# Expert blocks of a mixture-of-experts layer: order of the up columns, and how weight rows are laid on partitions

**Profiler page.** The page is one execution under the profiler, slowest core; times in us unless marked ns, Lnnn a source line. Parts: engine busy times, 40 slices in busy tenths (PEclk is TensorE's granted clock), DMA queues, the critical chain, the costliest instruction groups (busy, mean ns, idle before and its releaser), DMA issues.

```text
span 2648.6 us, 29173 instructions
## 1 busy us (share of the span) xinstructions
PE 2383.1 (90%) x11127; PEld 1971.8 (74%) x11127; DVE 1612.6 (61%) x1407; ACT 1216.0 (46%) x896; POOL 203.4 (8%) x191
## 2 busy tenths in 40 slices
PE   4999999999998999999639999999999999999970
PEld 3888888888887788888527777787777777877760
DVE  6466635713332245432557877877777778877758
ACT  3222122122221233211327777777676777777652
POOL 1000010000000100200430000000000000000005
PEclk9999999999999999999869999999999999999995
DMA  8352753743333444792359899999999999999954
GB/s 278 118 131 89 155 128 104 152 129 99 99 102 96 162 135 170 266 316 96 142 174 359 347 351 363 369 342 342 343 342 340 364 355 389 348 341 348 360 206 176
DMA packets 247690, 630.83 MB, mean 238 GB/s; under 512 B 25053, under 2 KB 115333, under 8 KB 241445
## 3 DMA queue, kind: packets, MB, share of 16 engines
q1 hardware_dynamic: 219332, 528.05, 54.6%
q0 software_dynamic: 15776, 66.42, 9.1%
q10 hardware_dynamic: 12512, 35.40, 3.6%
HBM read 573.51 MB, written 56.31 MB: 238 GB/s over the span
## 4 chain that ended last, share of the span: by engine, by line
PE 81%; DVE 13%; issue 3%; ACT 2%; DMA 1%; POOL 0%; DVEq 0%; ACTq 0%; SPq 0%; POOLq 0%
PE dn L1578 9%; PE dn L1580 9%; PE dn L1579 9%; PE dn L116 9%; PE dn L118 9%; PE dn L117 9%; PE ex L116 6%; PE ex L117 6%; PE ex L118 6%; DVE mlo L1019 1%; ACT mhi L727 1%; DVE wlo L1014 1%; PE ex L1578 1%; PE ex L1579 1%; PE ex L1580 1%
## 5 line engine op out<-in xcount | busy, mean ns | idle before, releaser
L1019 DVE TENSOR_TENSOR mlo<-raw,mhi 128x2048 fp32r<-128x2048 f32 x380 | 859.2, 2290 | 258.3 <-ACT mhi L727 256.2
L727 ACT ACTIVATE mhi<-raw 128x2048 fp32r<-128x2048 f32 x384 | 728.9, 1917 | 304.5 <-PE ex L118 163.5
L1014 DVE TENSOR_TENSOR wlo<-raw,whi 128x2048 fp32r<-128x2048 f32 x104 | 238.4, 2292 | 652.2 <-ACT whi L721 649.3
L721 ACT ACTIVATE whi<-raw 128x2048 fp32r<-128x2048 f32 x104 | 199.1, 1916 | 825.3 <-PE dn L1580 672.9
L1578 PE MATMUL dn<-xT_hi,whi 128*128 128x512 f32 x1024 | 400.9, 392 | 6.5 <-DVE xT_lo L1052 3.3
L1580 PE MATMUL dn<-xT_hi,wlo 128*128 128x512 f32 x1024 | 399.2, 390 | 0.0
L1579 PE MATMUL dn<-xT_lo,whi 128*128 128x512 f32 x1024 | 399.0, 390 | 0.0
L116 PE MATMUL dn<-mhi,xg_hi 128*128 128x512 f32 x1024 | 398.5, 389 | 0.3 <-DVE xg_lo L1512 0.3
L118 PE MATMUL dn<-mlo,xg_hi 128*128 128x512 f32 x1024 | 398.5, 389 | 0.0
L117 PE MATMUL dn<-mhi,xg_lo 128*128 128x512 f32 x1024 | 398.3, 389 | 0.0
L116 PE MATMUL ex<-mhi,h_hi 128*128 128x512 f32 x512 | 218.3, 426 | 45.1 <-DVE h_lo L1527 45.1
(11 more groups left out here) (364 smaller groups left out, 2465.2 us busy)
## 6 DMA issues: line engine op xcount, KB each, us to landing
raw<-in_w_gate SPq DMA_DIRECT2D x128, 1024.0 KB, 8.0
raw<-in_w_up SPq DMA_DIRECT2D x128, 1024.0 KB, 7.1
raw<-in_w_down SPq DMA_DIRECT2D x128, 1024.0 KB, 8.7
raw<-in_w_in SPq DMA_DIRECT2D x64, 1024.0 KB, 5.8
raw<-in_w_glu SPq DMA_DIRECT2D x16, 1024.0 KB, 5.4
raw<-in_w_o SPq DMA_DIRECT2D x16, 1024.0 KB, 9.0
sg_d<-sgst ACTq DMA_DIRECT2D x32, 256.0 KB, 2.8
raw<-in_w_out_a SPq DMA_DIRECT2D x8, 1024.0 KB, 5.7
```

Source lines behind the costliest of these rows:

```text
L721: act.activation(whi[:, s % RD, :], raw[:, s, :], ACT.Copy).then_inc(s_hi, 1)
L727: act.activation(mhi[:, i % RM, :], expert_raw(i % RAWM), ACT.Copy).then_inc(s_hi, 1)
L1014: tt(wlo[:, s % RD, :], raw[:, s, :], whi[:, s % RD, :].bitcast(F32), ALU.subtract).then_inc(s_lo, 1)
L1019: tt(mlo[:, i % RM, :], expert_raw(i % RAWM), mhi[:, i % RM, :].bitcast(F32), ALU.subtract)\
```

**Starting point.**

| | before |
|---|---|
| median of 3 runs | 2650.15 us (2649.38 to 2650.29) |
| the profiled execution: time, span | 2650.32 us, 2648.6 us |
| TensorE matmuls busy | 2383.1 us (90%) |
| VectorE busy | 1612.6 us (61%) |
| ScalarE busy | 1216.0 us (46%) |
| roundings of expert pieces to `mhi` on ScalarE | 384, mean 1917 ns |
| subtractions to `mlo` on VectorE | 380 recorded, mean 2290 ns |
| matmuls with gate and up weights, each of three lines | 1024, mean 389 ns |
| matmuls with down weights, each of three lines | 512, mean 414 to 426 ns |

**Reference program.**

```python
def expert_block(args):
    xblk, e = args                       # 128 rows of 2048
    hid = jax.nn.silu(xblk @ w_gate[e]) * (xblk @ w_up[e])   # weights 2048 x 1024
    return hid @ w_down[e]               # weights 1024 x 2048

yb = lax.map(expert_block, (xb, block_expert)).reshape(n_rows, d)
```

**Patch.** The last three up pieces (13, 14, 15) are used in two passes: columns 0 to 511 of all three first, then columns 512 to 1023. The product, transpose and split of the first 512 columns stand between the matmuls of the second pass, and those of the second 512 columns between the first down pieces. A down piece is now 128 whole rows of 2048 instead of 256 rows of 1024 columns, so each piece needs one of the eight 128-row parts of the hidden matrix, and writes all four `ex` banks. A gate or up piece has rows 2p and 2p+1 on partition p, and the transposes of the token rows take every second column of `xg` to match. Both halves of a block's result leave after its last down piece; before, half 0 left after piece 19. The second half of the next block's rows goes to banks `dn[:, 2:4]`. The diff, cut to its core:

```diff
@@ -449,19 +450,22 @@
             def expert_piece(i, e):
                 if i < 16:
-                    w, k, c = (w_gate, w_up)[i // 8], 2 * (i % 8), 0
+                    w, k, nk = (w_gate, w_up)[i // 8], 2 * (i % 8), 2
                 else:
-                    w, k, c = w_down, 2 * ((i - 16) % 4), (i - 16) // 4 * 1024
+                    w, k, nk = w_down, i - 16, 1
                 rows = w[0].rearrange("e k n -> (e k) n")
                 row = e * w.shape[2] + k * P
                 if not isinstance(row, int):
                     row = sp.snap(row)
-                return rows[bass.ds(row, 2 * P), c:c + 1024].rearrange("(k p) n -> p k n", p=P)
+                if i < 16:
+                    return rows[bass.ds(row, 2 * P), :].rearrange("(p k) n -> p k n", k=2)
+                return rows[bass.ds(row, P), :].rearrange("(k p) n -> p k n", p=P)
             def load_expert(i, e):
                 s = i % RAWM
-                sp.dma_start(expert_raw(s).rearrange("p (k n) -> p k n", k=2), expert_piece(i % PB, e))\
+                nk = 2 if i % PB < 16 else 1
+                sp.dma_start(expert_raw(s).rearrange("p (k n) -> p k n", k=nk), expert_piece(i % PB, e))\
                   .then_inc(s_rawm[s], 16)
             for i in range(RAW):
...
@@ -947,6 +951,11 @@
                     with act.If(count > 96):
                         store(b, half, P, cols)
+            def hidden_hi(b, c):
+                act.wait_ge(s_ht, b * 2 + c + 1)
+                act.activation(h_hi[:, 4 * c:4 * c + 4, :],
+                               dn[:, 2 + c, :].rearrange("p (k n) -> p k n", k=4), ACT.Copy).then_inc(s_hh, 1)
+
             def this_block(b):
                 for i in range(RM, PB):
                     hi_expert(b, i)
...
@@ -955,18 +964,14 @@
                         for c in range(2):
                             act.activation(hid[:, c * 512:(c + 1) * 512], dn[:, c, :], ACT.Silu)\
                                .then_inc(s_sil, 1)
-                    if i == 19:
-                        for c in range(2):
-                            act.wait_ge(s_ht, b * 2 + c + 1)
-                            act.activation(h_hi[:, 4 * c:4 * c + 4, :],
-                                           dn[:, 2 + c, :].rearrange("p (k n) -> p k n", k=4), ACT.Copy)\
-                               .then_inc(s_hh, 1)
+                    if i == 16:
+                        hidden_hi(b, 0)
+                    if i == 18:
+                        hidden_hi(b, 1)
+                    if i == 21:
                         block_rows_hi(b + 1, 0)
-                    if i == 22:
+                    if i == 23:
                         block_rows_hi(b + 1, 1)
-                act.wait_ge(s_used, b * PB + (Q_MOE + 20))
-                act.wait_ge(s_x1o, b * 32 + 16 * TT)
-                block_half_out(b, 0)
             def next_block(b):
                 for i in range(PB, PB + RM):
...
@@ -974,10 +979,12 @@
             def block_out(b):
                 act.wait_ge(s_used, b * PB + (Q_MOE + 24))
+                act.wait_ge(s_x1o, b * 32 + 16 * TT)
+                block_half_out(b, 0)
                 block_half_out(b, 1)
             block_rows_hi(0, 0)
-            block_rows_hi(0, 1, ex)
+            block_rows_hi(0, 1)
             act.wait_ge(s_tab, 1)
             with act.Fori(0, E - 1) as b:
                 this_block(b)
...
@@ -1505,29 +1512,37 @@
             lk.wait()
             ts(tab[:, NBLK + 1:NBLK + 2], inc[:, E - 1:E], float(E), None, ALU.add).then_inc(s_tab, 1)
-            def block_rows_lo(n, half, banks=dn):
+            def block_rows_lo(n, half):
                 for c in range(2):
                     dve.wait_ge(s_xh, n * 4 + 2 * half + c + 1)
                     k = 8 * half + 4 * c
-                    tt(xg_lo[:, k:k + 4, :], banks[:, c, :].rearrange("p (k n) -> p k n", k=4),
+                    tt(xg_lo[:, k:k + 4, :], dn[:, 2 * half + c, :].rearrange("p (k n) -> p k n", k=4),
                        xg_hi[:, k:k + 4, :].bitcast(F32), ALU.subtract).then_inc(s_xl, 1)
+
+            def hidden(b, c):
+                dve.wait_ge(s_sil, b * 2 + c + 1)
+                tt(hid[:, c * 512:(c + 1) * 512], hid[:, c * 512:(c + 1) * 512], dn[:, 2 + c, :],
+                   ALU.mult).then_inc(s_hm, 1)
+
+            def hidden_lo(b, c):
+                dve.wait_ge(s_hh, b * 2 + c + 1)
+                tt(h_lo[:, 4 * c:4 * c + 4, :], dn[:, 2 + c, :].rearrange("p (k n) -> p k n", k=4),
+                   h_hi[:, 4 * c:4 * c + 4, :].bitcast(F32), ALU.subtract).then_inc(s_hl, 1)
             def this_block(b):
                 for i in range(RM, PB):
                     lo_expert(b, i)
+                    if i == 16:
+                        dve.wait_ge(s_up0, b + 1)
+                        hidden(b, 0)
+                        hidden_lo(b, 0)
+                        dve.wait_ge(s_used, b * PB + (Q_MOE + 16))
+                        hidden(b, 1)
                     if i == 18:
-                        dve.wait_ge(s_used, b * PB + (Q_MOE + 16))
-                        for c in range(2):
-                            dve.wait_ge(s_sil, b * 2 + c + 1)
-                            tt(hid[:, c * 512:(c + 1) * 512], hid[:, c * 512:(c + 1) * 512], dn[:, 2 + c, :],
-                               ALU.mult).then_inc(s_hm, 1)
-                    if i == 19:
-                        for c in range(2):
-                            dve.wait_ge(s_hh, b * 2 + c + 1)
-                            tt(h_lo[:, 4 * c:4 * c + 4, :], dn[:, 2 + c, :].rearrange("p (k n) -> p k n", k=4),
-                               h_hi[:, 4 * c:4 * c + 4, :].bitcast(F32), ALU.subtract).then_inc(s_hl, 1)
+                        hidden_lo(b, 1)
+                    if i == 21:
                         block_rows_lo(b + 1, 0)
-                    if i == 22:
+                    if i == 23:
                         block_rows_lo(b + 1, 1)
             def next_block(b):
...
@@ -1791,74 +1806,95 @@
                     mm = pe.matmul(o, lhsT=tri[:], rhs=mask[:, t, :], start=(t == 0), stop=True)
             mm.then_inc(s_rnk, 1)
-            def rows_transpose(n, half, banks=dn):
+            def rows_transpose(n, half):
                 if half == 0:
                     pe.wait_ge(s_xg, n * 16 + 16)
-                elif banks is dn:
-                    pe.wait_ge(s_xl, n * 4 + 2)
+                by_pair = xg[:].rearrange("t (a p k) -> t a k p", p=P, k=2)
                 for k in range(8):
-                    mm = pe.transpose(banks[:, k // 4, (k % 4) * P:(k % 4 + 1) * P],
-                                      xg[:, (8 * half + k) * P:(8 * half + k + 1) * P], ident[:])
+                    mm = pe.transpose(dn[:, 2 * half + k // 4, (k % 4) * P:(k % 4 + 1) * P],
+                                      by_pair[:, 4 * half + k // 2, k % 2, :], ident[:])
                 mm.then_inc(s_xt, 1)
-            def expert_matmuls(s, banks, xh, xl, k0, first, last):
-
-                h = mhi[:, s % RM, :].rearrange("p (k n) -> p k n", k=2)
-                l = mlo[:, s % RM, :].rearrange("p (k n) -> p k n", k=2)
-                for k in range(2):
-                    for c in range(2):
-                        cs = slice(c * 512, (c + 1) * 512)
-                        mm = tokens_by(pe, banks[c], xh[:, k0 + k, :], xl[:, k0 + k, :], h[:, k, cs], l[:, k, cs],
-                                       first and k == 0, last and k == 1)
-                mm.then_inc(s_used, 1)
-
-            def expert_piece(b, i):
+            def hidden_transpose(b, c):
+                pe.wait_ge(s_hm, b * 2 + c + 1)
+                for k in range(4):
+                    mm = pe.transpose(dn[:, 2 + c, k * P:(k + 1) * P],
+                                      hid[:, (4 * c + k) * P:(4 * c + k + 1) * P], ident[:])
+                mm.then_inc(s_ht, 1)
+
+            def piece_ready(b, i):
                 if isinstance(b, int):
                     pe.wait_ge(s_lop, i + 1)
                 else:
                     pe.wait_ge(s_lo, lo_count(b, i))
+
+            def gate_up(i, columns):
+
                 i = i % PB
-                if i < 16:
-                    banks = [dn[:, 2 * (i // 8) + c, :] for c in range(2)]
-                    expert_matmuls(i % RM, banks, xg_hi, xg_lo, 2 * (i % 8), i % 8 == 0, i % 8 == 7)
-                else:
-                    banks = [ex[:, 2 * ((i - 16) // 4) + c, :] for c in range(2)]
-                    expert_matmuls(i % RM, banks, h_hi, h_lo, 2 * (i % 4), i % 4 == 0, i % 4 == 3)
+                h = mhi[:, i % RM, :].rearrange("p (k n) -> p k n", k=2)
+                l = mlo[:, i % RM, :].rearrange("p (k n) -> p k n", k=2)
+                for k in range(2):
+                    for c in columns:
+                        cs, kk = slice(c * 512, (c + 1) * 512), 2 * (i % 8) + k
+                        mm = tokens_by(pe, dn[:, 2 * (i // 8) + c, :], xg_hi[:, kk, :], xg_lo[:, kk, :],
```

(66 more changed lines are left out.)

**Estimate beforehand.** TensorE was taken to set the expert stage's pace, DMA engines second: 75.08 us a block less 6.6 leaves 68.5, taken as 69.5. Sixteen blocks save 90 us: 2650 - 90 + 2 = 2562 us, range 2543 to 2590.

**Effect.** The edit saved 3.3% of the run time.

| | before | changed |
|---|---|---|
| median | 2649.77 us, 4 runs (2648.80 to 2650.29) | 2561.20 us, 4 runs (2560.71 to 2562.68) |
| ratio | 1 | 0.9668, 95% interval 0.9653 to 0.9684 |
| span of the profiled execution | 2648.6 us | 2561.0 us |
| TensorE matmuls busy | 2383.1 us (90%) | 2349.0 us (92%) |
| idle time of `mlo` subtractions behind ScalarE | 256.2 us | 123.8 us |

A forecast was written before the change was run, and what follows sets the result against it.

The forecast's parts named there:

- Three terms go: Between up and down, TensorE's waits of 1.33 and 2.82 us and 2.44 us of slow clock vanish: 6.6 us of a block.
- The splits of the second and third down piece come just in time: Three up pieces free their places later in the changed kernel, so these two splits come just in time; no size given.
- Both result halves leaving together: Both halves leave ahead of the next block's roundings, estimated at up to 0.8 us of new wait.
- The new down pieces are part of the gain: Each down piece needs one eighth of the hidden matrix, so the second 512 columns have time until the fifth.
- The DMA engines become the second limit: In a block the DMA engines, busy 70.6 us at the old shapes, become second limit, eased somewhat by 8 KB runs.
- The way to a slower kernel: New row layout lowers DMA rate, weights set the pace, TensorE stutters at low clock: about 2700 us; chance of slower 0.03.
- The last half leaves about 2 us later: At the end of the expert stage, the last result half leaves about 2 us later, added to the forecast time.

**Why the prediction was right in sum, and where it missed.**

The main cause of the gain is that TensorE no longer stands still between the up and the down weights. Before, in each of 16 blocks, it waited 1.33 us for silu(gate) times up and 2.82 us for the split of the transposed result, and its clock then stood at 0.50 for the first down piece, 2.44 us more. With the last three up pieces used in two column passes, and this chain placed beside the second pass, all three are gone and the clock stays at 1.00; a block went from 75.1 to 69.5 us, both as means over the stage. Kept alone, with the layouts of the weights and the place of the result halves as before, the passes took the kernel from 2649.8 to 2541.2 us. Taken out alone, they cost the changed kernel 50.8 us (2612.0 instead of 2561.2).

Forecast were 2562 us, within 2543 to 2590; measured were 2561.2 us. Step by step:

- *Three terms go (the two waits and the slow clock), 6.6 us of a block, which leaves 68.5 us.* Right, and a little short. With the column passes as the only change a block took 68.27 us, 6.8 us less than the 75.09 us of before.
- *The splits of the second and third down piece come just in time.* Right, and tight: their two subtractions began at 2113.64 us and took 4.49 us together, so that the first ended at about 2115.9 us, and TensorE began the second down piece at 2115.98 us. The subtraction of the third was 1.6 us early.
- *Both result halves leaving together cost up to 0.8 us.* Right in kind and size. TensorE's matmuls waited 0.71 us on average in 14 blocks, and with the halves sent one at a time a block was 0.83 us and the kernel 10.6 us shorter. This wait was avoidable. It comes with the down pieces of 128 whole rows, as all four banks then end with the last piece.
- *The new down pieces are part of the gain, as they give the second half of the hidden matrix time until the fifth of them.* This step failed. Down pieces as before, with the passes kept, took 2561.9 us, the same. The second half is split 1 us before it would be missed: in the changed kernel this began at 2118.05 us and took 0.68 us, and the third down piece, the first that needs it in the old shape, started at 2119.73 us. Without the passes, the rest of the change took the kernel from 2650.1 to 2612.0 us. Whether the shape of the down pieces has a part in that, or only the chain run in two halves, was not tested.
- *The DMA engines become the second limit at 70.6 us for a block, eased by runs of 8 KB.* This failed too. With the passes alone, all pieces in the old shapes, a block took 68.27 us and TensorE never waited for weights. The busy share of the DMA engines times the length of a block is not a floor: it was 0.94 x 75.1 = 70.6 us before, and 1.01 x 68.3 = 69.0 us there. The way to a slower kernel, that the new row layout lowers the DMA rate, did not come either: the rate rose by some 3%.
- *What the strided transposes cost* was left out: 0.21 us of a block. With gate and up rows as before the kernel took 2557.0 us.
- *The last half leaves about 2 us later*: 1.7 us.

So the sum came out to a tenth of a microsecond of a block partly by luck. The forecast of 69.5 us stood 0.2 us above 68.5 + 0.8, and the only reason given was a DMA limit that did not come. Measured, in means over the stage: 68.27 us with the passes alone, 0.83 us for the halves that leave together, 0.21 us for the strided transposes that had no price, and 0.15 us more whose cause is open. That is 69.46 us.

**What to carry to other kernels.**

When a chain of small steps on other engines stands between two long runs of matmuls, split the end of the first run by output columns, so that half of the result goes down the chain while the other half is computed; count with the waits the slow clock behind them, here 2.44 us on top of 4.15. Then price what comes along with the reordering one part at a time: here the one part that mattered was worth 108.6 us by itself, and its companions gave 20 us of that back. A cost hidden by a wait and by a slow clock (the strided transposes, which changed nothing in the kernel before) shows up once both are gone. And read the length of a block over many blocks: here single ones differed by 0.4 us, more than some of the effects looked for.

**What the runs showed of the hardware.**

- A weight load of 128 x 128 float32 for a transpose took 206 ns with every second column read, 140 ns with columns in a row. By the Trainium skill, SBUF — State Buffer, section "Door 1: The DMA port swizzle (why `[64,N]` ≈ `[32,N]`)", float32 can be read at a stride of up to 4 for free; the load with a stride of 2 differs here, and the measurement decides.
- Runs of 8 KB moved weights at 423 to 424 GB/s (windows of five microseconds of the changed kernel, DMA share 1.01 to 1.02), runs of 4 KB at 410 GB/s (the kernel with the passes alone, share 1.03). Between 1700 and 1900 us most full windows of the two kernels lie within 2% of these rates. The Trainium skill, Perfetto Trace Analysis, section "DMA Optimizations", says that batching small transfers into larger ones, such as 2 KB into 4 KB or 8 KB, can improve throughput dramatically. From 4 KB to 8 KB the rate rose by 3% here, and the kernels timed with the longer runs were not faster for them; no run has 2 KB.
- After the same two waits of 0.88 and 1.49 us between up and down, the clock stayed up in 11 of 16 blocks and fell in 5. After 1.33 and 2.82 us it fell in all 16.
